# Finer steps at the start of a fused two-block kernel: input pieces, weight quarters and row tiles in another order

**Profiler page.** One profiled execution on the slowest core, in us unless ns is written; L12 is line 12 of the kernel. 1 busy time (PEld: TensorE's weight loads), 2 busy tenths in 40 slices (PEclk: granted clock), 3 DMA queues, 4 the chain that ended last, 5 costly groups with the idle time before them and its releaser, 6 DMA issues.

```text
span 836.3 us, 13102 instructions
## 1 busy us (share of the span) xinstructions
PE 819.2 (98%) x5363; PEld 731.9 (88%) x5363; DVE 598.8 (72%) x946; ACT 455.6 (54%) x801; POOL 96.4 (12%) x106
## 2 busy tenths in 40 slices
PE   6999999999999999999999999999999999999997
PEld 5878887789999888889998799999888999999885
DVE  5878767877666745567579766856768699999744
ACT  6656566545554634454485646652577655544433
POOL 4100000000000000000400000000000455555100
PEclk9999999999999999999999999999999999999999
DMA  9854634455655555465865433335643555565551
GB/s 325 229 169 139 229 117 154 166 161 188 217 193 187 172 194 201 151 206 152 255 187 172 133 111 105 101 101 172 207 152 101 167 186 194 164 198 181 185 188 50
DMA packets 85403, 143.47 MB, mean 172 GB/s; under 512 B 5042, under 2 KB 43216, under 8 KB 85344
## 3 DMA queue, kind: packets, MB, share of 16 engines
q1 hardware_dynamic: 83024, 137.11, 50.4%
q0 software_dynamic: 2160, 5.46, 2.2%
q10 hardware_dynamic: 160, 0.07, 0.0%
HBM read 141.05 MB, written 1.05 MB: 170 GB/s over the span
## 4 chain that ended last, share of the span: by engine, by line
PE 90%; DVE 5%; ACT 3%; DMA 1%; issue 0%; SPq 0%; DVEq 0%; ACTq 0%
PE PS L1266 87%; PE PS L1275 3%; DVE low_r L2338 1%; ACT WK_f L1844 1%; DMA low_f<-in_w_in_dram 1%; ACT high L1847 1%; DVE AR_f L2346 1%; DVE HTl_r L2338 0%; DVE X L2338 0%; ACT HTh L1847 0%; DVE HTl_f L2338 0%; DVE WK_f L2342 0%; DVE X L2346 0%; DVE WK_f L2338 0%; DVE st L2600 0%
## 5 line engine op out<-in xcount | busy, mean ns | idle before, releaser
L2338 DVE TENSOR_TENSOR low_r<-low_f,high 128x1024 fp32r<-128x1024 f32 (+2 forms) x255 | 325.4, 1319 | 82.2 <-ACT high L1847 81.9
L1847 ACT ACTIVATE high<-low_f 128x1024 fp32r<-128x1024 f32 (+1 forms) x263 | 257.2, 1027 | 74.2 <-DMA low_f<-in_w_down_dram 35.1
L1266 PE MATMUL PS<-HTh,high 128*128 128x256 f32 x872 | 249.0, 286 | 0.0
L1266 PE MATMUL PS<-HTl_r,high 128*128 128x256 f32 x872 | 246.6, 283 | 0.0
L1266 PE MATMUL PS<-HTh,low_r 128*128 128x256 f32 x840 | 237.6, 283 | 0.0
L1266 PE MATMUL PS<-high,AR_r 128*128 128x512 f32 (+1 forms) x656 | 193.5, 376 | 1.0 <-DVE AR_f L2346 1.0
L1266 PEld LDWEIGHTS PS<-HTh,high 128*128 128x128 f32 x872 | 166.5, 191 | 1.3 <-issue 1.0
L1266 PEld LDWEIGHTS PS<-HTl_r,high 128*128 128x128 f32 x872 | 166.6, 191 | 0.1
L1266 PEld LDWEIGHTS PS<-HTh,low_r 128*128 128x128 f32 x840 | 160.5, 191 | 0.0
L1266 PEld LDWEIGHTS PS<-high,AR_r 128*128 128x128 f32 (+1 forms) x656 | 116.6, 180 | 25.3 <-DVE AR_f L2346 1.2
L1266 PE MATMUL PS<-low_r,AR_r 128*128 128x512 f32 (+1 forms) x328 | 121.1, 373 | 0.0
(11 more groups left out here) (183 smaller groups left out, 852.0 us busy)
## 6 DMA issues: line engine op xcount, KB each, us to landing
low_f<-in_w_in_dram SPq DMA_DIRECT2D x40, 1024.0 KB, 5.2
low_f<-in_w_up_dram SPq DMA_DIRECT2D x38, 1024.0 KB, 5.2
low_f<-in_w_down_dram SPq DMA_DIRECT2D x27, 1024.0 KB, 4.9
low_f<-in_w_out_dram SPq DMA_DIRECT2D x8, 1024.0 KB, 5.1
low_f<-in_w_xkv_dram SPq DMA_DIRECT2D x4, 1024.0 KB, 5.4
low_f<-in_w_branch_gla_dram SPq DMA_DIRECT2D x2, 1024.0 KB, 5.1
low_f<-in_w_branch_nsa_dram SPq DMA_DIRECT2D x2, 1024.0 KB, 5.0
low_f<-in_w_xq_dram SPq DMA_DIRECT2D x2, 1024.0 KB, 5.3
```

What stands on the lines that cost most here:

```text
L1266: return nc.tensor.matmul(o, l, r, start=start, stop=stop, skip_group_check=True)
L1847: return nc.scalar.activation(o, i, ACT.Copy, bias=0.0, scale=1.0)
L2338: return nc.vector.tensor_tensor(o, a, b, op)
```

**Old kernel.**

| what | value |
| --- | --- |
| median of three runs | 837.97 us |
| the profiled execution, its own time | 838.11 us |
| span of its profile | 836.3 us |
| PE busy, share of the span | 819.2 us, 98% |
| DVE busy / ACT busy | 598.8 us / 455.6 us |
| first transpose of X starts | 4.22 us |
| longest wait of PE | 4.1 us, for the first constants |
| second and third longest | 1.8 us at 9.3 us, 1.0 us later |

**Task.**

```python
x = inputs["x"]                                # 1 x 256 x 1024, f32
h = rmsnorm(x, norm_attn_g)                    # x * rsqrt(mean(x*x) + 1e-6) * g
u = h @ w_in                                   # 1024 x (2*1024 + 1024 + 512 + 2*1024)
u_q, u_k, u_v, u_pool, u_gate = jnp.split(u, splits, axis=-1)
q, k = rope_partial(u_q, cos, sin), rope_partial(u_k, cos, sin)
...                                            # attention, pooling, gates, MLP, second block
```

**Change tried.** The loads of X and of the first two quarters of unit 0 alternate; quarters 2 and 3 of unit 0 are split each by itself; the squares of X move behind the splits of unit 1; unit 1 is loaded in two halves; and on TensorE the blocks k of unit 0 go by pairs, row tile 0 and row tile 1 in turn.

```diff
-    def wide(self, key, j, K=8, bank=None, evac=False):
+    def wide(self, key, j, K=8, bank=None, evac=False, pairs=False):
...
-                self.step("wide", key=key, j=j, u=u, k0=k0, i=i, use=uses[i], last=last)
+                if not (pairs and k0 == 0):
+                    self.step("wide", key=key, j=j, u=u, k0=k0, i=i, use=uses[i], last=last, ks=range(4))
+                else:
+                    for q in range(2):
+                        self.step("wide", key=key, j=j, u=u, k0=k0, i=q, use=uses[q], last=last,
+                                  ks=range(2 * i, 2 * i + 2))
...
             self.turn_ht(0, i, 0, "X", self.big)
             if i == 0:
                 self.step("quarter_hi", k=0)
-        self.step("quarter_hi", k=1)
+        for k in range(1, 4):
+            self.step("quarter_hi", k=k)
         for i in range(2):
             self.step("quarter_lo", k=i)
             self.turn_lo(0, i, 0)
-        self.step("split_hi", u=0, parts=(1,))
-        self.step("split_lo", u=0, parts=(1,))
-        self.step("first_squares", i=0)
         for i in range(2):
+            self.step("quarter_lo", k=2 + i)
             self.turn_ht(0, i, 1, "X", self.big)
+            if i == 0:
+                self.step("split_hi", u=1, parts=(0,))
+        self.step("split_hi", u=1, parts=(1,))
         for i in range(2):
-            self.step("split_hi", u=1, parts=(i,))
             self.turn_lo(0, i, 1)
             self.step("split_lo", u=1, parts=(i,))
-        self.step("first_squares", i=1)
+        for i in range(2):
+            self.step("first_squares", i=i)
         for i in range(2):
             self.step("first_roots", i=i)
...
-        first = self.wide("q", 0, evac=True)
+        first = self.wide("q", 0, evac=True, pairs=True)
...
             for j in range(2):
                 for i in range(2):
                     h = slice(512 * j, 512 * j + 512)
                     nc.sync.dma_start(X[:, i, h], xd[:, i, h]).then_inc(s_x[i][j], 16)
-            w0 = v3(low[0][0][:], 4, 512)
-            for k in range(2):
-                nc.sync.dma_start(w0[:, k], first[:, k]).then_inc(s_w0[k], 16)
+                nc.sync.dma_start(w0[:, j], first[:, j]).then_inc(s_w0[j], 16)
             nc.sync.dma_start(w0[:, 2:4], first[:, 2:4]).then_inc(loaded[0], 16)
-            load(1)
+            second = S.plan[1][3][0][1]
+            w1 = v3(low[1][0][:], 4, 512)
+            nc.sync.dma_start(w1[:, 0:2], second[:, 0:2]).then_inc(s_w1, 16)
+            nc.sync.dma_start(w1[:, 2:4], second[:, 2:4]).then_inc(loaded[1], 16)
```

More of the change, by code:

```diff
@@ L1147, in two_blocks @@
         s_w0 = [sem(f"load_quarter{k}") for k in range(2)]
+        s_w1 = sem("load_second")
         s_qh, s_ql = sem("quarter_hi"), sem("quarter_lo")
@@ L1281, in unit_ready @@
             def unit_ready(u, k):
-                if u == k == 0:
-                    pe.wait_ge(s_ql, 1)
+                if u == 0 and k % 2 == 0:
+                    pe.wait_ge(s_ql, k // 2 + 1)
                 else:
@@ L1341, in wide @@
                     pe.wait_ge(s_ht, HT_AT[HT_STAGE[key], i, k0 // 4])
-                if k0 == 0:
+                if k0 == s["ks"][0] == 0:
                     open_bank(use)
                 src = MEMT if key == "vx" else HT
-                for k in range(4):
+                for k in s["ks"]:
                     unit_ready(s["u"], k)
@@ L1350, in wide @@
                     m.then_inc(use.full[0], 1)
-                elif i == 1:
+                elif i == 1 and k == 3:
                     m.then_inc(s_unit, 1)
@@ L1857, in split_hi @@
                 half, slot = K * n // 2, u % NSLOT
-                act.wait_ge(loaded[slot], load_count[u])
+                if u == 1 and 0 in s["parts"]:
+                    act.wait_ge(s_w1, 16)
+                else:
+                    act.wait_ge(loaded[slot], load_count[u])
                 if u >= NSLOT:
@@ L1873, in quarter_hi @@
                 k = s["k"]
-                act.wait_ge(s_w0[k], 16)
-                cp(high[0][:, 512 * k:512 * k + 512], low[0][0][:, 512 * k:512 * k + 512]).then_inc(s_hi if k else s_qh, 1)
+                if k < 2:
+                    act.wait_ge(s_w0[k], 16)
+                else:
+                    act.wait_ge(loaded[0], 16)
+                h = slice(512 * k, 512 * k + 512)
+                cp(high[0][:, h], low[0][0][:, h]).then_inc(s_hi if k % 2 else s_qh, 1)
             def warm(s):
@@ L2378, in quarter_lo @@
                 h = slice(512 * k, 512 * k + 512)
-                if k:
-                    dve.wait_ge(s_hi, 1)
-                else:
-                    dve.wait_ge(s_qh, 1)
-                tt(low[0][1][:, h], low[0][0][:, h], high[0][:, h], ALU.subtract).then_inc(s_lo if k else s_ql, 1)
+                if k % 2:
+                    dve.wait_ge(s_hi, k // 2 + 1)
+                else:
+                    dve.wait_ge(s_qh, k // 2 + 1)
+                tt(low[0][1][:, h], low[0][0][:, h], high[0][:, h], ALU.subtract).then_inc(s_lo if k % 2 else s_ql, 1)
             def gain0(s):
@@ L3238, in sync_program @@
             first = S.plan[0][3][0][1]
+            w0 = v3(low[0][0][:], 4, 512)
             for j in range(2):
```

**Predicted.** TensorE was taken as the bound nearly everywhere, with the gain capped at the first turn of q: 0.82 us slack + 0.2 us earlier eviction, about 1.0 us. So 837.97 - 1.0 = 837.0 us, range 835.9 to 838.2.

**Outcome.** The edit hardly moved the run time (-0.13%).

| | before | with the change |
| --- | --- | --- |
| median of 20 executions each | 838.07 us (837.54 to 839.72) | 837.10 us (836.67 to 838.37) |
| ratio, with its 95% interval | | 0.9987 (0.9981 to 0.9993) |
| span of the profiled execution | 836.3 us | 835.1 us |
| first matmul of unit 0 | 9.31 us | 8.79 us |
| unit 0 done, its slot loaded anew | 17.14 us | 15.27 us |

The kernel is faster by 0.13%, about 1.0 us, within 0.2%. The profile of the changed kernel says where. First its page: the work is the same.

The account below looks back on a forecast made before the run.

Parts of the forecast that it names:

- The first matmul starts near 8.7 us, and the 0.43 us wait for the low half goes: Start of unit 0 on TensorE: first matmul near 8.7 us, not 9.31; low-half wait of 0.43 us gone; together 1.0 us.
- The clock may stay up, TensorE is then about 2 us ahead: From 10.4 us, where the clock stood at 0.51: a shorter gap may keep it up, TensorE about 2 us ahead.
- It will not keep that lead; the eviction caps the gain: At the first turn of q: gain capped at 0.82 + 0.2, about 1.0 us, whether or not the clock stays up.
- The eviction comes 0.2 us earlier: First q eviction: begins near 26.15 us, not 26.34, ends at 26.8, not 27.01; squares end near 17.3, roots about 17.7.
- Between the end of the eviction and the turn there are 0.82 us of slack to be won: Before the change, q's first eviction ended at 27.01 us and TensorE took up the turn at 27.83: 0.82 us slack.
- both terms: The two parts of the cap at the turn of q: 0.82 us of slack plus 0.2 us of earlier eviction.
- the forecast of 1.0: Gain at the first turn of q, about 1.0 us, said to stay to the end because TensorE is the bound again.
- the first term: First eviction of q: comes earlier by 0.2 us.
- The clock falls behind the new wait and the kernel ends slower: Turn of q: 1 us stall, then 3 us at half speed cost 1.6 us, ending near 838.6; no separate chance given.

**Why the prediction was right, and where a term was off.**

The forecast was 837.0 us, the measured time 837.10 us, ratio 0.9987 (0.9981 to 0.9993). The main cause of the outcome: the change gives TensorE a lead of 1.87 us at the end of the first weight unit (15.27 us in place of 17.14), but the first turn of q cannot start before ScalarE has evicted the first q tile, and that comes only 0.49 us earlier (25.85 us in place of 26.34). TensorE waits 0.43 us for it, a wait that the kernel before did not have, and the turn starts at 26.57 us in place of 27.83. From the start of the turn to the end, the two kernels take the same time within 0.1 us (808.5 us), as do all six variants (808.3 to 808.6 us), so the turn is where the gain is settled. With ScalarE's squares cut to 32 columns on top of the change, the eviction came at 25.02 us, the wait went, the turn started at 25.94 us and the kernel took 836.21 us, 0.93 us less than the change with the row tiles in the old order took on the same chip (837.14 us; the change itself was not run there). An addition of 1.22 us on VectorE ahead of the eviction moved the eviction by 0.81 us and took the kernel to 837.80 us. So with the change in, the chain of ScalarE and VectorE up to that eviction sets the turn. Before the change TensorE did: it reached the turn without a wait, 0.82 us after the eviction had ended. That is read from the profile and was not tested by an experiment: cutting the squares in the kernel before left the time as it was (ratio 1.0000, 0.9991 to 1.0009), but it left the eviction where it was too (26.32 us), since ScalarE there waited for VectorE.

Point by point:

- *The first matmul starts near 8.7 us, and the 0.43 us wait for the low half goes.* It started at 8.79 us and the wait was gone. One thing was not foreseen: no wait was left ahead of the first matmul either, as the turning of X took TensorE until then, with a wait of 0.42 us for the third piece of X in it. With the alternating loads alone the first matmul started at 8.84 us, but the kernel took 837.80 us, ratio 0.9999 (0.9990 to 1.0008): TensorE then waited 1.31 us for the low half of unit 0.
- *The clock may stay up, TensorE is then about 2 us ahead.* The lead was 1.87 us; the granted clock was 1.00 from 10.4 to 11.8 us, where it had been 0.51.
- *It will not keep that lead; the eviction caps the gain.* Shown, as above. With the change but the row tiles in the old order, unit 0 ended 0.75 us later and the turn only 0.14 us later, and the kernel took 837.14 us, ratio 0.9980 (0.9971 to 0.9989): no loss to be seen. Taking the two row tiles in turn, by which TensorE gets part of its lead, brings nothing that the runs can show, as the cap eats it.
- *The eviction comes 0.2 us earlier.* This term was mis-sized; it came 0.49 us earlier. I had let the squares end near 17.3 us and the roots of both rows stand together behind them at 17.7, so that the splits of the third weight unit came some 0.2 us earlier than before. In the trace the last square ends at 17.04 us, the roots of row 0 are taken right then, while VectorE still works on the sum of row 1, only the pair of row 1 is left for 17.61 us, and the splits of the third unit start at 17.81 us in place of 18.41. Before the change ScalarE waited 1.18 us for VectorE ahead of the roots; with it VectorE waits 0.59 us for ScalarE's last square. So it is now ScalarE's own list that sets this part of the chain.
- *Between the end of the eviction and the turn there are 0.82 us of slack to be won.* So it was in the profiled execution, which had its clock fall at 10.3 us. In the profile of the kernel before with short squares the clock did not fall, the turn came at 27.24 us, and the slack was 0.25 us, with the eviction where it had been. That execution was the fastest of its 11 (837.36 us, median 837.83), so it shows how small the slack can be and not how small it mostly is. The sum over both terms is 0.49 + 0.25 = 0.74 to 0.49 + 0.82 = 1.31 us. Between the profiled executions before and with the change the turn in fact moved by 1.26 us, more than the forecast of 1.0; the medians differ by 0.97 us, as the changed kernel's profiled execution (836.85 us) lies 0.25 us below its median. So the mechanism held, but that 1.0 us came out so closely is in part luck: the first term was 0.29 us too small, and the medians differ by about as much less than the two profiled executions.
- *The clock falls behind the new wait and the kernel ends slower.* It did not: the wait was 0.43 us and not 1 us, the granted clock was 1.00 in every stretch from 25 to 60 us, and the matmuls behind the turn started 0.23 us apart.

What moves the eviction is a point that the prediction saw only half. Measured from the moment ScalarE starts on the second half of the first weight unit, the first eviction follows after 16.9 us in the kernel before, also with the alternating loads alone; after 16.6 us with the finer splits and the old order of loads; and after 16.2 us with both. In the kernel before VectorE stood still for 0.85 us up to 14.57 us, waiting for ScalarE's larger pieces. With the finer splits it works on without a pause from 10.3 us to the first root, and then its late start, in the old order of loads, reaches the eviction: 0.59 us later at the second half of the second weight unit, 0.60 us later at the eviction. Neither half of the change was worth much alone: the alternating loads gave a ratio of 0.9999 (0.9990 to 1.0008), the rest of the change without them 0.9995 (0.9986 to 1.0003). Each of the distances rests on one profile, and the two kernels that differ only in TensorE's order of the row tiles have 16.2 and 16.1 us, so a tenth means nothing.

Not settled is how the 0.97 us between the medians divide between the earlier eviction and TensorE's own pace at the start in either kernel, as the profiles show one execution each.

**What to carry to other kernels.**

When a busy engine is given a lead, look for the next place where it takes something from another engine, and work out when that will be ready by its own chain: the gain is the slack found there plus what the change moves that chain, and no more. A finer order on the engine in the lead is then worth nothing; a shorter chain on the other engine is what pays. And a slack read from one profile holds for the clock and the pace of that execution; read it in a second one before counting on it.

**What the runs showed of the hardware.**

TensorE starts slow, and the granted clock of the profile does not show it. In the kernel before, the first transposes of X take 421 ns each from 4.2 us on and the last ones 272 ns, from 6.8 us on, with the granted clock at 1.00 all along. In the changed kernel, where TensorE waits 0.42 us at 6.35 us, the transposes stay near 420 ns to the end at 8.8 us and the first matmuls start 0.59, 0.42 and 0.43 us apart up to 10.23 us, as they did in the kernel before from 11.8 us at a granted clock of 0.50, which is 1.2 GHz, the lower of its two levels; from 10.51 us on they start 0.23 us apart. The stretches of the changed kernel in that time (us, busy time of PE, PEld, DVE, ACT and POOL, granted clock, DMA share, GB/s) give a clock of 1.00:

```profile
8.00:9.30 1.30, 1.27 (x5) 0.85 (x4) 1.09 (x3) 0.63 (x1) 0.86 (x1) 1.00 1.03 394
9.30:10.40 1.10, 1.10 (x4) 0.82 (x3) 1.04 (x3) 0.78 (x2) 1.10 (x3) 1.00 1.06 410
```

Pace is therefore to be read from the starts of matmuls of one shape, not from the clock column alone. The moment differs between executions: with the addition of 128x1024 on VectorE the slow pace lasted to 12.3 us, and with the squares cut to 32 columns the matmuls started 0.23 us apart from 9.19 us on, though both kernels are the same up to there. The Trainium skill, TensorE: Matmul & The Clock Gate, section "What's actually happening", says that the array starts at 1.2 GHz and goes to 2.4 GHz once it has been busy, and that the number of slow matmuls differs from run to run of one kernel; the traces agree with both, by the starts 0.43 and then 0.23 us apart and by the different moments of the step.

The fall of the clock behind the first wait is likewise a matter of the execution. The profile with the fall has a mean granted clock of 0.996. Beside the experiments, 8 of 54 executions of the kernel before had 0.996, and their median is 838.89 us against 838.25 us of the others on the one chip, 838.49 against 838.00 on the other. Of the 20 executions of the changed kernel none had it, nor of the 11 with the alternating loads alone; with the change and the old order of loads 2 of 11 had. That hints that the shorter gap ahead of the first matmul keeps the clock up, but the kernel before with the squares cut to 32 columns, whose gap was 1.37 us, had none in 11 either, so it is not shown.

The landing of the same loads moves between executions: ScalarE could start on the second half of the first weight unit anywhere from 9.40 to 9.81 us in the eight profiles, with no order in it that follows the change. Those 0.41 us are nearly as much as the whole shift of the eviction by the change, 0.49 us, so the kernels are better compared by the distance from this moment.
